# Re-cutting the second layer's MLP pieces in a two-layer hybrid decoder step

## What was changed

The second layer's pieces become 4, 4, 4, 5, with windows of two groups for most of them. A piece of four tiles has one column group of 512 (this holds for the four-tile piece of the first layer too), and the relu tile `rlt` is then used as two buffers of 512 instead of three of 384. The first `f2` unit of a column group waits for its squares one hidden chunk at a time. The tap table, which sets how many taps are done at least by each position, holds in all groups and not only in the first three. In the sample groups the state transposes stand behind the units of D, the two prompt-state transposes go to separate halves of a bank, and v_s is computed after A1. The second layer's w_out is loaded in group 9 after A9, not in group 8 after C2.

```diff
-PIECES = [(0, 0, 2), (0, 2, 4), (0, 6, 6), (0, 12, 5), (1, 0, 6), (1, 6, 6), (1, 12, 5)]
+PIECES = [(0, 0, 2), (0, 2, 4), (0, 6, 6), (0, 12, 5), (1, 0, 4), (1, 4, 4), (1, 8, 4), (1, 12, 5)]
...
-WINDOW = [((1, "A6"), (3, "A8")), ((3, "A9"), (6, "A8")), ((6, "A9"), (9, "A8")), ((9, "A9"), (12, "A8")), ((12, "A9"), (15, "A8")),
-          ((15, "A9"), (18, "N2"))]
+WINDOW = [((1, "A6"), (3, "A8")), ((3, "A9"), (6, "A8")), ((6, "A9"), (9, "A8")), ((9, "A9"), (11, "A8")), ((11, "A9"), (13, "A8")),
+          ((13, "A9"), (15, "A8")), ((15, "A9"), (18, "N2"))]
...
 def groups1(k):
     n = NTF[k]
-    return [(0, n)] if n <= 2 else [(0, (n + 1) // 2), ((n + 1) // 2, n // 2)]
+    return [(0, n)] if n in (2, 4) else [(0, (n + 1) // 2), ((n + 1) // 2, n // 2)]
+def rl_depth(k):
+    return (2, 512) if NTF[k] == 4 else (3, 384)
+def square_of(k, b, t, c):
+    j = 0 if t < groups1(k)[0][1] else 1
+    return [x for x in range(n1u(k)) if unit1(k, b, x)[1:] == (j, c)][0] + 1
...
# TensorE, f2
-                pe.wait_ge(S.a_f, b1(k) + b * n1u(k) + squares_for(k, b, t))
+                first = half == 0 and t in [t0 for t0, _ in groups1(k)]
+                if not first:
+                    pe.wait_ge(S.a_f, b1(k) + b * n1u(k) + squares_for(k, b, t))
...
                 for c in range(8):
+                    if first:
+                        pe.wait_ge(S.a_f, b1(k) + b * n1u(k) + square_of(k, b, t, c))
                     ins = pe.matmul(ps[2 + u % 2][:], lhsT=aT[:, c, t * 128:(t + 1) * 128], rhs=W[2 + half][:, c, :], start=(c == 0),
                                     stop=(c == 7))
# TensorE, order in a group
                 wo(m)
+                units(units_at(m, "D"))
                 if isamp(m):
                     states(m)
-                units(units_at(m, "D"))
# TensorE, prompt_states
-                pe.wait_ge(S.a_sp8, 2 * l + 1)
-                    ins = pe.transpose(ps[4][0:2, c * 128:(c + 1) * 128], CX[:, c, 256:258], ident[:])
+                    ins = pe.transpose(ps[4][0:2, 256 + c * 128:384 + c * 128], CX[:, c, 256:258], ident[:])
# ScalarE, f1 (and the same rl(k, u) in square)
-                    act.wait_ge(S.a_f, u - 2)
+                    act.wait_ge(S.a_f, max(u - rl_depth(k)[0] + 1, b1(k)))
...
-                act.activation(out=rl[u % 3][:, :n], in_=ps[u % 2][:, :n], func=AF.Relu).then_inc(S.a_rl, 1)
+                act.activation(out=rl(k, u)[:, :n], in_=ps[u % 2][:, :n], func=AF.Relu).then_inc(S.a_rl, 1)
# ScalarE, order in a group: states(m) now ends before its evictions, which follow as states_out(m)
                 units(units_at(m, "D"))
+                if isamp(m):
+                    states_out(m)
# VectorE
-                if m is not None and m < 3:
+                if m is not None and m < 18:
                     some_taps(m, max(0, TAPS[pos] + 62 * m - taps[0]))
...
+                units(units_at(m, "A1"), m)
+                even(m, "A1")
+                if isamp(m):
+                    vout(m)                # was the end of vnorm(m); its store moves behind A1 too
# GpSimd
+                if m == 9:
+                    pool.wait_ge(S.p_wo, 2 * TI(m))
+                    load_wout(1)           # after A9
...
-                if m == 8:
-                    pool.wait_ge(S.p_wo, 2 * TI(m + 1))
-                    load_wout(1)           # after C2
```

More of the change, by code:

```diff
@@ L336, in build_nc @@
         ps = [es.enter_context(nc.psum_tensor("ps%d" % i, [128, 512], F32)) for i in range(8)]
-        rl = [rlt[:, i * 384:(i + 1) * 384] for i in range(3)]
         junk = rlt[:, 0:D]
@@ L401, in bank_wo, with rl @@
             return i if m == 0 else 4 + i
+        def rl(k, u):
+            n, w = rl_depth(k)
+            return rlt[:, u % n * w:(u % n + 1) * w]
         def xmix(m, tt):
@@ L686, in sync_engine @@
                     load_gb(1, 1)
-                for pos in ("N2", "A5", "A6", "A7", "A8"):
+                for pos in ("N2", "A5", "A6", "A7", "A8", "A9", "B", "N1", "A1"):
                     units(units_at(m, pos))
@@ L691, in sync_engine @@
                     sp.dma_start(out=vs_o[ly(m), :, :], in_=gv[:, 1, :]).then_inc(S.ovs, 16)
-                for pos in ("A9", "B", "N1", "A1", "A2"):
-                    units(units_at(m, pos))
+                units(units_at(m, "A2"))
                 if m == 0:
@@ L1192, in prompt_states @@
                 act.wait_ge(S.p_nt, NC(qn1(min(m + 1, NM - 1)) + 1))
-                act.wait_ge(S.p_sp8, 2 * l + 1)
+                act.wait_ge(S.p_sp8, 2 * l + 2)
                 act.activation(out=xnf[0:30, 0:256], in_=ps[4][0:30, 0:256], func=AF.Copy, scale=0.5).then_inc(S.a_sp8, 1)
-                act.wait_ge(S.p_sp8, 2 * l + 2)
-                act.activation(out=xnf[0:2, 256:512], in_=ps[4][0:2, 0:256], func=AF.Copy).then_inc(S.a_sp8, 1)
+                act.activation(out=xnf[0:2, 256:512], in_=ps[4][0:2, 256:512], func=AF.Copy).then_inc(S.a_sp8, 1)
             def states(m):
-                n = NSS * ly(m)
                 act.wait_ge(S.p_yb, 2 * (m + 1))
@@ L1207, in states, with states_out @@
                     act.activation(out=q3([tcp, th][c][:, 480:512]), in_=CXS[:, c, :, 8:10], func=AF.Copy).then_inc(S.a_sc, 1)
+            def states_out(m):
+                n = NSS * ly(m)
                 for s4 in range(4):
@@ L1248, in square @@
                 act.wait_ge(S.a_rl, u + 1)
-                act.activation(out=aT[:, hc, t0 * 128:(t0 + n_t) * 128], in_=rl[u % 3][:, :128 * n_t], func=AF.Square).then_inc(S.a_f, 1)
+                act.activation(out=aT[:, hc, t0 * 128:(t0 + n_t) * 128], in_=rl(k, u)[:, :128 * n_t], func=AF.Square).then_inc(S.a_f, 1)
             def final_sq(k, t):
@@ L1456, in vnorm, with vout @@
                                       op0=ALU.subtract, op1=ALU.mult).then_inc(S.d_vn, 1)
[L1457 to L1466, removed]
+            def vout(m):
+                l = ly(m)
+                x = XM[m % 2][:, 1, :]
+                dve.tensor_scalar(out=gv[:, 1, :], in0=gv[:, 0, :], scalar1=vst[:, 0, 6:7], scalar2=vst[:, 0, 9:10],
+                                  op0=ALU.subtract, op1=ALU.mult).then_inc(S.d_vo, 1)
+                dve.wait_ge(S.lnl, 32 * (l + 1))
+                dve.wait_ge(S.d_vo, 3 * l + 1)
+                dve.tensor_tensor(out=gv[:, 1, :], in0=gv[:, 1, :], in1=x[:, 0:512], op=ALU.mult).then_inc(S.d_vo, 1)
+                dve.wait_ge(S.d_vo, 3 * l + 2)
+                dve.tensor_tensor(out=gv[:, 1, :], in0=gv[:, 1, :], in1=x[:, 512:1024], op=ALU.add).then_inc(S.d_vo, 1)
             def yc(m):
@@ L1660, in vector_engine @@
                 ya(m, 1)
-                for pos in ("A1", "A2"):
-                    units(units_at(m, pos), m)
-                    even(m, pos)
+                units(units_at(m, "A1"), m)
+                even(m, "A1")
+                if isamp(m):
+                    vout(m)
+                units(units_at(m, "A2"), m)
+                even(m, "A2")
                 units(units_at(m, "K"), m)
```

## The computation

```python
for l in range(2):                               # prompt and sample rows alike
    h = rmsnorm(x, norm1_g[l])
    u, v, b_a, b_g, c_b, c_c, c_x = split(h @ w_in[l])       # 1024 -> 2304
    v  = layernorm(gelu(v), a_ln_g, a_ln_b)                  # an output for the sample rows
    ya = gelu(u) * (tril(W_s) @ v + bias)                    # chunks of 128, 8 heads
    g  = b_a * sigmoid(b_g)                                  # last 30 rows are an output
    yb = silu(layernorm(causal_dwconv31(g) + b))             # 31 taps
    cx = c_c * c_x                                           # last 2 rows are an output
    yc = c_b * causal_dwconv3(cx)
    x  = x + concat(ya, yb, yc) @ w_out[l]                   # 1024 -> 1024
    x  = x + square(relu(rmsnorm(x, norm2_g[l]) @ w_ff1[l])) @ w_ff2[l]   # 4096 wide
y = rmsnorm(x, norm_f_g)
```

## Where the time went without the edit

| | before |
|---|---|
| median of 3 runs | 1551.69 us (1551.09 to 1667.28) |
| the profiled execution's own time | 1551.22 us |
| span in the profile, slowest core (of 8: 1529.2 to 1549.6 us) | 1549.6 us |
| TensorE matmul, busy | 1459.0 us (94%) |
| VectorE, busy | 981.5 us (63%) |
| ScalarE, busy | 633.3 us (41%) |
| chain that ended last | PE 79%, DVE 7%, issue 6%, DMA 4%, ACT 2%, POOL 1% |
| weight loads W<-w_ff | 224 of 512 KB, 8.9 us to landing |
| moved by DMA | 223.33 MB, mean 144 GB/s |

### Profiler output for the unedited kernel

How to read it: one execution, slowest core, us unless ns; L and a number is a source line. 1 busy time by engine, 2 the same in 40 slices (tenths; PEclk the granted TensorE clock), 3 DMA queues, 4 the chain that set the end, 5 groups by cost and what they waited for, 6 DMA issues and landing times.

```text
span 1549.6 us, 29684 instructions; the slowest of 8 cores (1529.2 to 1549.6 us)
## 1 busy us (share of the span) xinstructions
PE 1459.0 (94%) x9434; PEld 885.9 (57%) x9434; DVE 981.5 (63%) x2124; ACT 633.3 (41%) x1316; POOL 287.6 (19%) x432
## 2 busy tenths in 40 slices
PE   5688989999999999799999999999998999989997
PEld 4455656567665655456656665656555555545554
DVE  3885768688784754656778675767666764643213
ACT  2232425345443533434435434425336244444343
POOL 5212211121111122211211111111112111112111
PEclk9677889999999999999999999999999999999999
DMA  9978889966797679999755598555567665579982
GB/s 170 187 125 124 165 138 222 174 95 135 126 223 131 124 107 164 172 215 227 146 92 127 103 213 177 114 82 124 82 150 194 119 124 83 105 149 213 141 128 77
DMA packets 168345, 223.33 MB, mean 144 GB/s; under 512 B 7070, under 2 KB 141442, under 8 KB 168194
## 3 DMA queue, kind: packets, MB, share of 16 engines
q0 software_dynamic: 135232, 131.09, 58.7%
q1 hardware_dynamic: 32962, 90.34, 18.2%
HBM read 309.68 MB, written 42.80 MB: 227 GB/s over the span
## 4 chain that ended last, share of the span: by engine, by line
PE 79%; DVE 7%; issue 6%; DMA 4%; ACT 2%; POOL 1%; DVEq 0%; ACTq 0%; POOLq 0%; SPq 0%
PE ps L1016 28%; PE ps L1001 26%; PE ps L727 11%; PE ps L930 8%; PE ps L781 3%; DMA Win<-w_in 2%; DVE acc L1349 2%; PE ps L836 1%; DVE xn L1362 1%; DMA hd<-uv 1%; DVE XF L1557 1%; PE ps L914 1%; DMA XM<-xin 0%; DVE th L1445 0%; ACT rlt L1259 0%
## 5 line engine op out<-in xcount | busy, mean ns | idle before, releaser
L1001 PE MATMUL ps<-h2T,W 128*128 128x384 bf16 (+1 forms) x3328 | 511.0, 309 | 6.8 <-ACT rlt L1234 6.7
L1016 PE MATMUL ps<-W,aT 128*128 128x512 bf16 x2176 | 498.7, 384 | 7.1 <-DVE XF L1557 5.8
L1001 PEld LDWEIGHTS ps<-h2T,W 128*128 128x128 bf16 x3328 | 325.1, 99 | 162.0 <-issue 15.8
L1349 DVE SCALAR_TENSOR_TENSOR acc<-G,cA,acc 128x256 f32<-128x256 f32 x960 | 402.6, 479 | 0.3
L1557 DVE TENSOR_TENSOR XF<-ps,XF 128x512 f32<-128x512 f32 x272 | 187.7, 690 | 289.6 <-PE ps L1016 289.0
L1016 PEld LDWEIGHTS ps<-W,aT 128*128 128x128 bf16 x2176 | 212.4, 99 | 251.7 <-issue 29.6
L1234 ACT ACTIVATE rlt<-ps 128x384 bf16<-128x384 f32 (+1 forms) x416 | 187.0, 450 | 367.1 <-PE ps L1001 365.2
L1717 POOL DMA_DIRECT2D W<-w_ff x224 | 171.0, 766 | 793.0 <-PE ps L1016 434.4
L727 PE MATMUL ps<-hT,Win 128*128 128x256 bf16 (+1 forms) x2016 | 239.3, 275 | 9.3 <-DMA Win<-w_in 4.6
L727 PEld LDWEIGHTS ps<-hT,Win 128*128 128x128 bf16 x2016 | 193.3, 100 | 53.1 <-issue 14.7
L1249 ACT ACTIVATE aT<-rlt 128x384 bf16<-128x384 bf16 (+1 forms) x416 | 194.8, 475 | 0.0
(11 more groups left out here) (125 smaller groups left out, 730.3 us busy)
## 6 DMA issues: line engine op xcount, KB each, us to landing
W<-w_ff POOLq DMA_DIRECT2D x224, 512.0 KB, 8.9
XF<-xm SPq DMA_DIRECT2D x32, 512.0 KB, 12.4
xm<-XM SPq DMA_DIRECT2D x15, 1024.0 KB, 4.5
xf<-XF SPq DMA_DIRECT2D x17, 512.0 KB, 8.9
y<-XF SPq DMA_DIRECT2D x17, 512.0 KB, 2.7
XM<-xin SPq DMA_DIRECT2D x8, 1024.0 KB, 9.7
XM<-xf SPq DMA_DIRECT2D x8, 1024.0 KB, 9.0
hd<-uv SPq DMA_DIRECT2D x11, 512.0 KB, 8.4
```

The source lines that it names most:

```text
L1001: ins = pe.matmul(ps[u % 2][:, 0:n], lhsT=W[uh][:, c, hc % 4 * 128:(hc % 4 + 1) * 128], rhs=h2T[:, t0:t0 + n_t, c, :], start=(c == 0), sto ...
L1016: ins = pe.matmul(ps[2 + u % 2][:], lhsT=aT[:, c, t * 128:(t + 1) * 128], rhs=W[2 + half][:, c, :], start=(c == 0), stop=(c == 7))
L1349: ins = dve.scalar_tensor_tensor(out=dst, in0=src, scalar=bcw(l, k, c), in1=dst, op0=ALU.mult, op1=ALU.add)
```

## Expected

TensorE was taken to bound the kernel, so time comes only from cheaper matmuls or closed gaps. Terms -4 - 1 - 8 + 6 = -7 us gave 1545 us, within 1528 to 1562.

## Measured

The kernel now needs 1.0% more time.

| | before | after |
|---|---|---|
| median | 1551.39 us (4 runs) | 1565.56 us (1564.24 to 1568.81, 4 runs) |
| after to before | | 1.010, 95% interval 1.0076 to 1.0123 |
| the profiled execution's own time | | 1568.81 us |
| span in the profile, slowest core | | 1566.7 us (of 8: 1551.4 to 1566.7) |

The account below looks back on a forecast made before the run.

Parts of the forecast that it names:

- the taps by table add no work: Tap table held in all groups: claimed to add no work, so no term in the sum.
- the 32 additional weight loads: Weight loads: the 32 more should hide, since the DMA has room; no term in the sum.
- strongest way to a slower time: Shorter blocks outrun weight loads, TensorE waits 3 us in each of 12 blocks: about 1583 us; slower by over 2%: 0.05.
- New cost, forecast 6 us: First second-product tile after a single-group block waits for eviction and squares: about 0.4 us in each of 16 blocks, +6 us.
- Matmuls, forecast -5 us: Fewer, wider first-product matmuls: -4 us in the first layer's four-tile piece, -1 us in the second layer.
- Gaps, forecast -8 us: Last-sample-group stretch: state transposes moved behind the units of D close about 4 us in each layer, -8 us.

## Review

### Why the prediction was wrong

The prediction said 1545 us (1528 to 1562), 7 us faster; measured were 1565.56 us, slower by 1.0% (0.76 to 1.23%).

**The step that failed** was that the rest costs nothing: "the taps by table add no work", and new costs were looked for only in the squares and in the weight loads. No work was added indeed (VectorE 981.5 us busy before, 980.2 after). But VectorE works through its list in order, and the order is what the re-cut and the table changed. The windows of two pieces of four end at A8 of groups 13 and 15; the final norms of the piece run there, shortly ahead of the norm product that the next group's transposes need. Between the two stand taps, at A8 mostly those that the table brings forward, at A9 three for each first-product unit, and few matmuls cover the time. In group 17 four taps of A3, three of them by the table, stand so ahead of its second norm product. TensorE waited 4.6 and 4.5 us in groups 13 and 15 and 2.4 us in group 17, where before it was 0, 2.1 and 0.

**The main cause, shown:** with the pieces of before put back and all else as changed, the kernel took 1.0005 of the time before (1549.90 us), so the re-cut of the second layer costs the 1% (about 15 us; 17.0 us on the mean of six cores, from group 9 to the end). With the re-cut kept and only the taps of groups 13, 15 and 17 moved behind the norm product, it took 1.0041 (1552.78 us): about 9 of these 15 us, of which the trace places 7.6 in groups 13 to 17, are that queue and the slower clock behind its waits (0.52 of full speed in the 3.4 us behind the wait of 4.6 us). With a quarter less weight traffic in the second layer it took 1.0098 (1562.01 us): the 32 additional weight loads cost nothing that the ratio can resolve, as the prediction said. Its strongest way to a slower time, 3 us of waiting for weights in each of 12 blocks, did not come about either: there was one such wait, in group 9, of 0.2 to 4.9 us on the eight cores, and before it was 0 to 4.1 us.

**What else the re-cut costs** is read from the trace and not run by itself: the first second-product unit behind a single-group block takes 2.47 us and not 1.89, seven times in the second layer, 4.1 us. The rest, 2 to 5 us, is open; the wait on a weight load in group 9 may be part of it.

**New cost, forecast 6 us** (the first second-product unit of a block waits for the last squares when the block has one column group): right in kind. It was put at 0.4 us in 16 blocks and measured as 0.58 us in 8, 4.6 us; a mixer step hides it in the others. A list of waits does not show it, because the matmuls of the unit are only stretched.

**Matmuls, forecast -5 us** (fewer, wider first-product matmuls): -2 us (513.5 to 511.6 us for all first products). The step that failed here is taking busy time divided by count as the price (125, 173 and 229 ns for 256, 384 and 512 columns). From start to start, in a run at full clock, such matmuls are 109, 163 and 216 ns apart in the trace, which makes, for the first layer's piece of four, 512 x 109 = 55.8 us against 256 x 216 = 55.3 us. The Trainium skill's page "TensorE: Matmul & The Clock Gate", section "Wait — 56ns, not 53.3ns?", gives the columns over 2.4 GHz plus about 2.5 ns from start to start at full clock; the three spacings here agree.

**Gaps, forecast -8 us** (the state transposes of the two sample groups, 8 and 17, moved to where they need not wait): their waits fell from 7.5 us to 2.1 us, and group 8 took 55.4 us and not 59.9, its idle time 3.4 and not 7.0. This term was about right; in group 17 a new wait of the norm transposes took the place of what was won.

**Not seen at all:** groups 3 to 7 of the first layer, 367.4 us before and 377.1 after. The run with the second layer's pieces put back has this loss too (378.2 us); its ratio of 1.0005 comes about because group 8 and the last groups won about as much. Two things make it. The single column group halves the units of the piece, and with them the taps that ride on units: with two groups put back there, on top of the moved taps, groups 3 to 7 took 371.2 us, and the ratio went from 1.0041 to 1.0022, about 3 us, with intervals that overlap. Of the other 4 us, 3.5 lie in group 3, where the trace shows the queue of groups 13 and 15 again: the table brings four taps to A8 of that group, eleven stand ahead of the norm product, and TensorE waits for it 4.1 us and before 0.6. That the table makes this is read from the trace; no run moved the taps of group 3 alone. Taking the table away is no cure: with it in the first three groups only, the changed kernel took 1.0301, since 41.1 us of TensorE's time went into waiting for unfinished taps.

### What to carry to other kernels

When work is cut anew, an engine far from full (VectorE at 63%) can still set the time: list, for each step that the bounding engine waits for, what stands ahead of it in the queue of the engine that makes it, above all where two periodic things now fall together. Put filler behind such a step, not ahead of it; eleven taps ahead of a 2.5 us product cost TensorE a wait of 4.6 us, and with one ahead and the others behind it was 0.5 us. Price matmuls by their spacing in a run at full clock, not by busy time over count. When a run that puts one part back comes out at the old time, look stretch by stretch whether a loss and a gain cancel in it.

### What the runs showed of the hardware

- After 4.5 us without a matmul TensorE's next 3.4 us had a granted clock of 0.52; with that wait at 0.5 us the clock stayed at 1.00.
- The DMA engines' busy share was no measure of what this kernel waits for: in a middle stretch (1050 to 1100 us) it rose from 0.56 to 1.04, and with a quarter fewer second-layer weight bytes it was 0.77 and the time 1.0098 of that before (1.0100 with all of them).
